# Delta-rule outputs made by channel instead of by token in a hybrid decoder layer

### Which function is being tuned?

```python
h = rmsnorm(x, norm_in_w)                         # x: 2048 x 1024 per core
qkv, z_g, b_g, a_g, gate_b, gate_c, h_c, z_c = split(h @ w_in)
q, k, v = split(silu(causal_depthwise_conv4(qkv)))    # 8 heads x 128
q = l2norm(q) * 128 ** -0.5; k = l2norm(k)
beta = sigmoid(b_g); g = -exp(A_log) * softplus(a_g + dt_bias)
# per head: S_t = a_t S_{t-1} (I - beta_t k_t k_t^T) + beta_t k_t v_t^T ; o_t = q_t S_t
o = gated_delta_rule_chunked(q, k, v, g, beta)
o = rmsnorm(o, gdn_norm_w) * silu(z_g)            # the norm is per head, over 128
y_c = gate_b * (causal_depthwise_conv3(gate_c * h_c) + conv_b) * silu(z_c)
out = rmsnorm(x + concat(o, y_c) @ w_out, final_norm_w)
```

### What does the change do?

The output products swap their operands: the state and the solved rows are the weights, and bank 7 collects the outputs with channels on partitions. Z is projected by channel as well. The mean square per token, now a sum over partitions, is made by products of a 128x128 matrix of ones with the squares of the outputs and with the scaled squares of q (which stand for the l2norm of q), summed in one PSUM bank; the sum appears on every partition, and its logarithm and exponential are taken on 128x512. `Ob`, the query gram `QQ`, the turns `TU` and their eviction are gone; VectorE writes `mixT`. Declarations of tiles and semaphores, and the waits of SyncE and GpSimd (now on `mix_ok`), are cut; the conversion that fills `onesr` once is in the diff.

```diff
@@ -25,12 +25,12 @@
 PROJ = {"k": 0.0, "q": 3.2, "v": 10.8}
 CONV = {"k": 6.4, "q": 8.6, "v": 17.6}
 Z_AT = 14.0
-TURN_K, GRAM, QQ_AT, TURN_V = 11.0, 12.0, 17.2, 26.5
+TURN_K, GRAM, TURN_V = 11.0, 12.0, 26.5
 WINDOW = 25.0
 SOLVE, BACK, SPREAD = 21.5, 37.5, 45.0
 INV = {"Q": 49.1, "QT": 49.7, "Q2": 52.1, "QU": 52.7, "Q2T": 54.7, "Q2W": 56.9, "Q4T": 57.5, "Q4W": 60.3}
 SCAN, TILE = 60.0, 5.0
-OUT_AT, TURN_O = 87.4, 90.0
+NORM_AT, OUT_AT = 81.9, 87.4
 T_CONV = NU * T + 100.0
 T_OUT = T_CONV + 128 * 2.0 + 10.0
 
...
@@ -59,13 +59,12 @@
         for s in "kqv":
             uses.append((o + PROJ[s], o + PROJ[s] + 4.1, ("P" + s, n)))
             uses.append((o + CONV[s], o + CONV[s] + 3.2, ("C" + s, n)))
-        uses.append((o + Z_AT, o + Z_AT + 4.5, ("Z", n)))
+        uses.append((o + Z_AT, o + Z_AT + 4.2, ("Z", n)))
         uses.append((o + TURN_K, o + TURN_K + 1.5, ("KT", n)))
         uses.append((o + GRAM, o + GRAM + 3.4, ("G0", n)))
         uses.append((o + GRAM + 0.4, o + GRAM + 4.2, ("G1", n)))
-        uses.append((o + QQ_AT, o + QQ_AT + 1.8, ("QQ", n)))
         uses.append((o + TURN_V, o + TURN_V + 1.6, ("VT", n)))
-        uses.append((o + TURN_O, o + TURN_O + 1.2, ("TU", n)))
+        uses.append((o + NORM_AT, o + NORM_AT + 4.2, ("N", n)))
         for i, at in INV.items():
             uses.append((o + at, o + at + 1.6, (i, n)))
     for m in range(32):
...
@@ -602,13 +598,11 @@
                 yield from conv("q")
                 yield from projection("v")
                 key = ("Z", n)
-                for tt in range(4):
-                    for c in range(8):
-                        yield T * n + Z_AT + 0.11 * (8 * tt + c)
-                        if tt == 0 and c == 0:
-                            wait_free(pe, key)
-                        i = pe.matmul(bank(key)[:, tok(tt)], lhsT=hT[:, c, tok(4 * tb + tt)], rhs=w[:, c, 384:512],
-                                      start=(c == 0), stop=(c == 7))
+                for c in range(8):
+                    yield T * n + Z_AT + 0.4 * c
+                    if c == 0:
+                        wait_free(pe, key)
+                    i = pe.matmul(bank(key)[:, :], lhsT=w[:, c, 384:512], rhs=hT[:, c, blk(tb)], start=(c == 0), stop=(c == 7))
                 filled(key, i)
                 yield from conv("v")
 
...
@@ -632,12 +626,6 @@
                         i = pe.matmul(bank(key)[:, jj * 256:(jj + 1) * 256].rearrange("p (a n) -> p a n", a=2),
                                       lhsT=kq[:, r, 0, j], rhs=kq[:, r, :, j], start=True, stop=True)
                     filled(key, i)
-                yield T * n + QQ_AT
-                key = ("QQ", n)
-                wait_free(pe, key)
-                for j in range(4):
-                    i = pe.matmul(bank(key)[:, tok(j)], lhsT=kq[:, r, 1, tok(j)], rhs=kq[:, r, 1, tok(j)], start=True, stop=True)
-                filled(key, i)
                 yield T * n + TURN_V
                 key = ("VT", n)
                 wait_read(pe, ("Cv", n))
...
@@ -711,22 +699,23 @@
                         pe.wait_ge(qc_ok, n + 1)
                         if n:
                             pe.wait_ge(read[7], n)
-                    pe.matmul(PB[7][:, tok(j)], lhsT=qc[n % 3][:, tok(j)], rhs=s[:], start=True, stop=False)
-                    i = pe.matmul(PB[7][:, tok(j)], lhsT=AQ[:, r, j, :], rhs=yv[j % 2][:], start=False, stop=True)
+                    pe.matmul(PB[7][:, tok(j)], lhsT=s[:], rhs=qc[n % 3][:, tok(j)], start=True, stop=False)
+                    i = pe.matmul(PB[7][:, tok(j)], lhsT=yv[j % 2][:], rhs=AQ[:, r, j, :], start=False, stop=True)
                 i.then_inc(full[7], 1)
 
-            def turn(n):
-
-                yield T * n + TURN_O
-                key = ("TU", n)
-                pv = bank(key)[:, 0:256].bitcast(BF16)
-                pe.wait_ge(ob_ok, n + 1)
+            def norms(n):
+
+                yield T * n + NORM_AT
+                key = ("N", n)
                 wait_free(pe, key)
-                for j in range(4):
-                    i = pe.transpose(out=pv[:, tok(j)], in_=ob[:, j, :], identity=identb[:])
-                filled(key, i)
-
-            play(decays(), *[f(n) for n in range(NU) for f in (project, gram, invert, scan, turn)])
+                if n == 0:
+                    pe.wait_ge(onesr_ok, 1)
+                pe.wait_ge(q2_ok, n + 1)
+                pe.matmul(bank(key)[:, :], lhsT=onesr[:], rhs=q2[:], start=True, stop=False)
+                pe.wait_ge(o2_ok, n + 1)
+                filled(key, pe.matmul(bank(key)[:, :], lhsT=onesr[:], rhs=o2[:], start=False, stop=True))
+
+            play(decays(), *[f(n) for n in range(NU) for f in (project, gram, invert, scan, norms)])
 
             for c in range(8):
                 n = NH + c
...
@@ -829,15 +818,15 @@
                 wait_full(act, ("Cq", n))
                 if n >= 4:
                     act.wait_ge(qc_ok, n - 3)
+                    act.wait_ge(q2_ok, n - 3)
                 taken(("Cq", n), act.activation(out=kq[:, r, 1, :], in_=bank(("Cq", n))[:, :], func=AF.Silu))
                 yield T * n + PROJ["v"] + 3.3
                 shifted("v")
                 yield T * n + Z_AT + 3.8
                 wait_full(act, ("Z", n))
                 if n >= 4:
-                    act.wait_ge(ob_ok, n - 3)
-                taken(("Z", n), act.activation(out=zs[:, 4 * r:4 * r + 4, :].rearrange("p a n -> p (a n)"),
-                                               in_=bank(("Z", n))[:, :], func=AF.Silu))
+                    act.wait_ge(read[7], n - 3)
+                taken(("Z", n), act.activation(out=zs[:, r, :], in_=bank(("Z", n))[:, :], func=AF.Silu))
                 yield T * n + CONV["v"] + 2.3
                 wait_full(act, ("Cv", n))
                 if n:
...
@@ -848,20 +837,21 @@
 
 
                 h = slice(4 * (n % 4), 4 * (n % 4) + 4)
-                o = slice(4 * ((n - 3) % 4), 4 * ((n - 3) % 4) + 4)
                 yield T * n + WINDOW if n >= 0 else 12.0
                 if 0 <= n < NU:
                     act.wait_ge(nk_ok, 4 * (n + 1))
                     own.up(act.activation(out=sk[:, h], in_=nk[:, h], func=AF.Ln, bias=EPS))
                 if n >= 3:
-                    act.wait_ge(mo_ok, n - 2)
-                    own.up(act.activation(out=ro[:, o], in_=mo[:, o], func=AF.Ln))
+                    wait_full(act, ("N", n - 3))
+                    if n >= 4:
+                        act.wait_ge(mix_ok, n - 3)
+                    taken(("N", n - 3), act.activation(out=rn[:], in_=bank(("N", n - 3))[:, :], func=AF.Ln, bias=128.0 * EPS * EPS))
                 if 0 <= n < NU:
                     own.wait(act)
                     act.activation(out=sk[:, h], in_=sk[:, h], func=AF.Exp, scale=0.5).then_inc(sk_ok, 1)
                 if n >= 3:
-                    own.wait(act)
-                    act.activation(out=ro[:, o], in_=ro[:, o], func=AF.Exp, scale=-0.5).then_inc(ro_ok, 1)
+                    wait_read(act, ("N", n - 3))
+                    act.activation(out=rn[:], in_=rn[:], func=AF.Exp, scale=-0.5).then_inc(rn_ok, 1)
                 if n + 1 < NU:
                     act.wait_ge(td_ok, n + 2)
                     if n >= 1:
...
@@ -888,20 +878,17 @@
                     wait_chain_full(act, n, j, 1)
                     act.wait_ge(pk_ok, n + 1)
                     act.mul(out=yv[j % 2][:], in_=PB[b][:, 0:128], mul=pk[:, 4 * r + j:4 * r + j + 1]).then_inc(read[b], 1)
+                yield T * n + SCAN + 19.2
+                if n:
+                    wait_full(act, ("N", n - 1))
+                act.wait_ge(full[7], n + 1)
+                act.activation(out=o2[:], in_=PB[7][:, :], func=AF.Square, scale=128.0 ** -0.5).then_inc(o2_ok, 1)
                 yield T * n + SCAN + 20.0
-                act.wait_ge(read[7], n + 1)
-                for j in range(4):
-                    act.activation(out=junk2[:, j, :], in_=Ob[:, j, :], func=AF.Square,
-                                   accum_out=so[:, 4 * r + j:4 * r + j + 1]).then_inc(osq_ok, 1)
-
-            def turned(n):
-                hd, tg = divmod(n, 4)
-                yield T * n + TURN_O + 0.6
-                wait_full(act, ("TU", n))
-                taken(("TU", n), act.mul(out=mixT[:, hd, blk(tg)], in_=bank(("TU", n))[:, 0:256].bitcast(BF16), mul=gnw[:, 0:1]))
-
-            play(*[window(n) for n in range(-1, NU + 3)], *[f(n) for n in range(NU) for f in (project, invert, scan, turned)])
-
+                act.activation(out=q2[:], in_=kq[:, r, 1, :].bitcast(F32), func=AF.Square, scale=(128.0 * EPS) ** 0.5).then_inc(q2_ok, 1)
+
+            play(*[window(n) for n in range(-1, NU + 3)], *[f(n) for n in range(NU) for f in (project, invert, scan)])
+
+            act.wait_ge(mix_ok, NU)
             for n in range(32):
                 a = n % 2
                 for i4, (dst, func) in enumerate(((Csb, AF.Copy), (None, None), (Bsb, AF.Copy), (szc, AF.Silu))):
...
@@ -931,6 +918,8 @@
```

(64 more changed lines are left out.)

### Where does the old version spend its time?

How to read it: one execution, slowest core, us unless ns; L and a number is a source line. 1 busy time by engine, 2 the same in 40 slices (tenths; PEclk the granted TensorE clock), 3 DMA queues, 4 the chain that set the end, 5 groups by cost and what they waited for, 6 DMA issues and landing times.

```text
span 1281.1 us, 25381 instructions; the slowest of 8 cores (1257.8 to 1281.1 us)
## 1 busy us (share of the span) xinstructions
PE 1049.7 (82%) x6277; PEld 687.9 (54%) x6277; DVE 647.6 (51%) x1925; ACT 571.5 (45%) x1314; POOL 549.8 (43%) x1389
## 2 busy tenths in 40 slices
PE   1278878878868869887888887886679999999997
PEld 0255666656656647665666665665534444444443
DVE  2544545656546655655664664554434434433433
ACT  3644445645645555564654654563322222222221
POOL 0106645655655564565664564465024343331000
PEclk9998979989989997998997998897579999999999
DMA  9501131131130130021112103112066223301553
GB/s 207 152 25 35 31 56 28 31 55 35 34 55 24 35 64 23 25 52 38 31 37 54 34 23 56 35 25 49 3 128 103 34 34 52 49 1 55 148 161 115
DMA packets 73964, 71.39 MB, mean 56 GB/s; under 512 B 38976, under 2 KB 56160, under 8 KB 73824
## 3 DMA queue, kind: packets, MB, share of 16 engines
q1 hardware_dynamic: 54032, 48.75, 13.6%
q0 software_dynamic: 19792, 21.01, 11.0%
HBM read 71.80 MB, written 18.94 MB: 71 GB/s over the span
## 4 chain that ended last, share of the span: by engine, by line
PE 49%; DMA 13%; issue 12%; DVE 11%; ACT 10%; SPq 4%; DVEq 1%; ACTq 0%; POOL 0%; POOLq 0%
PE p_pb L739 17%; PE p_pb L754 9%; PE p_pb L656 6%; DMA scr_uv<-s_UVb 5%; PE p_pb L583 4%; PE p_pb L596 4%; DVE s_Xf L1019 3%; DMA s_UVc<-scr_uv 3%; DMA scr_x<-s_Xf 2%; SPq L390 2%; PE p_pb L703 2%; PE p_pb L632 2%; DMA s_xt<-x 1%; ACT L855 1%; ACT L827 1%
## 5 line engine op out<-in xcount | busy, mean ns | idle before, releaser
L583 PE MATMUL p_pb<-s_hT,s_wbuf 128*128 128x512 bf16 x768 | 237.9, 402 | 0.0
L739 PE MATMUL p_pb<-s_hT,s_wbuf 128*128 128x512 bf16 x1024 | 223.2, 381 | 0.0
L483 POOL TENSOR_TENSOR s_tw<-s_Xb,s_UVb 32x15 f32<-32x15 f32 (+7 forms) x480 | 139.7, 291 | 120.0 <-DMA s_Xb<-scr_x 67.4
L486 POOL TENSOR_TENSOR s_UVb<-s_UVb,s_tw 32x15 f32<-32x15 f32 (+7 forms) x480 | 149.0, 310 | 69.8 <-POOL s_tw L483 1.8
L739 PEld LDWEIGHTS p_pb<-s_hT,s_wbuf 128*128 128x128 bf16 x1024 | 100.7, 98 | 122.1 <-issue 2.7
L703 PE MATMUL p_pb<-s_zt,s_W 128*128 128x128 f32 x128 | 45.2, 353 | 111.4 <-DVE s_zt L1093 96.1
L890 ACT ACTIVATE s_yv<-p_pb,s_pk 128x128 fp32r<-128x128 f32 x128 | 47.8, 373 | 165.6 <-PE p_pb L703 165.6
L703 PEld LDWEIGHTS p_pb<-s_zt,s_W 128*128 128x128 f32 x128 | 26.8, 210 | 141.7 <-issue 141.7
L528 POOL TENSOR_TENSOR s_acc<-s_Bsb,s_acc 128x512 f32<-128x512 f32 x32 | 40.4, 1262 | 129.1 <-DVE s_xp L1147 129.1
L610 PE MATMUL p_pb<-s_wbuf,s_hT 128*128 128x128 bf16 x1024 | 90.1, 223 | 0.0
L583 PEld LDWEIGHTS p_pb<-s_hT,s_wbuf 128*128 128x128 bf16 x768 | 65.0, 102 | 45.9 <-issue 12.1
(11 more groups left out here) (161 smaller groups left out, 2359.2 us busy)
## 6 DMA issues: line engine op xcount, KB each, us to landing
s_wbuf<-wsg POOLq DMA_DIRECT2D x16, 1024.0 KB, 9.7
s_xt<-x SPq DMA_DIRECT2D x16, 512.0 KB, 9.2
s_Grow<-scr_g SPq DMA_DIRECT2D x32, 256.0 KB, 3.3
scr_x<-s_Xf SPq DMA_DIRECT2D x32, 256.0 KB, 2.0
s_xr<-x SPq DMA_DIRECT2D x16, 512.0 KB, 5.5
y<-s_yt SPq DMA_DIRECT2D x16, 512.0 KB, 3.6
s_wo<-wout POOLq DMA_DIRECT2D x4, 1024.0 KB, 23.2
s_Xb<-scr_x SPq DMA_DIRECT2D x128, 8.0 KB
```

The lines of the kernel that those rows point to most:

```text
L483: own.up(pool.tensor_tensor(out=tw[:, 0:i, i:16], in0=x[:, 0:i, i:i + 1].to_broadcast([32, i, 16 - i]), in1=u[:, i:i + 1, i:16].to_broadca ...
L486: own.up(pool.tensor_tensor(out=u[:, 0:i, i:16], in0=u[:, 0:i, i:16], in1=tw[:, 0:i, i:16], op=ALU.subtract))
L583: i = pe.matmul(bank(key)[:, :], lhsT=w[:, c, col[s]:col[s] + 128], rhs=hT[:, c, blk(tb)], start=(c == 0), stop=(c == 7))
L739: i = pe.matmul(bank(key)[:, :], lhsT=wbuf[n % 2][:, ch, col:col + 128], rhs=hT[:, ch, blk(tb)], start=(ch == 0), stop=(ch == 7))
```

### How long did it take before?

| what | value |
|---|---|
| median of three executions | 1278.79 us (1276.13 to 1317.29) |
| profiled execution | 1282.61 us, span 1281.1 us of the slowest core |
| TensorE (PE) busy over the span | 1049.7 us, 82% |
| VectorE (DVE) / ScalarE (ACT) / GpSimd (POOL) busy | 647.6 / 571.5 / 549.8 us |
| 0 to 95 us (norm of the input, turns) | PE 36.15 us busy |
| 95 to 735 us (units) | PE 525.26, DVE 365.39, ACT 343.96, POOL 361.54 us busy; granted clock 0.92 |
| 735 to 1000 us (last units, first short-convolution groups) | PE 214.66, DVE 130.01, ACT 114.81, POOL 113.23 us busy; granted clock 0.85 |
| 1000 to 1281 us (short convolution, output projection) | PE 273.61 us busy; granted clock 1.00 |

### What did the forecast say?

In-order queues holding up scan and gram were taken to pace the eight-head stage. The chain's -0.85 us, about -1.0 us a unit with relief, gave -32 us over 32 units, and perhaps 3 us at scan end: 1245 us, range 1220 to 1275.

### Did it help?

The kernel now needs 0.87% more time.

The changed kernel takes 1287.68 us in the median of eight executions, the kernel before 1277.88 us, also over eight (the 1278.79 us above are its first three). The ratio is 1.0087, with a 95% interval of 1.0053 to 1.0121: a little slower, where 1245 us was forecast.

What follows compares the result with a forecast made beforehand.

Steps and rivals of the forecast that it cites:

- The sum on the chain: Eight-head stage, per unit: -0.94 us query-square reads, -0.71 us turned-output eviction, +0.8 us wider norm functions; about -0.85 us.
- a little relief: VectorE's queue in the eight-head stage: some relief, taking the chain's -0.85 us to about -1.0 us a unit.
- The step that failed: ScalarE's window: the norm's logarithm and exponential on 128x512 add 0.8 us to the chain; no term for TensorE's clock.
- even or slightly lighter: TensorE's work: drops the query gram (0.7 us a unit) and four turns, gains two products of about 0.5 us.
- The way it might end slower: Window waiting for a TensorE product holds ScalarE's evictions one more microsecond a unit: about 1311 us; over 2% slower, chance 0.09.
- The end of the scan: End of the scan: the last outputs need no turning, perhaps 3 us saved.

### Why was the prediction wrong?

**The cause of the loss.** The changed kernel takes the logarithm and the exponential of the norm on 128x512 inside ScalarE's window (the stretch behind a table load in which it takes logarithms and exponentials), ahead of an eviction (`yv`, a copy out of PSUM) that TensorE waits for. That puts `yv` 0.67 us later (4.11 us behind the table load in place of 3.44), TensorE idles there for 1.39 us in the median in place of 0.91, and its granted clock falls to 0.50, which is 1.2 GHz in place of 2.4, for 3.4 to 10.2 us close behind the wait in 10.9 of 18 ordinary units. Before, 2.5 of 18 had a half clock, and 0.75 of them at this place (means of the eight cores; ordinary are units 4 to 27 but for the last of each head, which waits 3 to 9 us at another product and falls in both kernels). With these two functions moved behind `yv`, all work kept, the kernel took 1247.88 us, 2.6% less than before the change; with them where the change put them, 1287.68 us.

**The sum on the chain: half right.** The prediction reckoned a gain of 1.0 us a unit: 0.94 us of VectorE's reads of the query squares and 0.71 us of the eviction of the turned outputs gone, 0.8 us of window added, and a little relief. At full clock the unit went from 23.14 to 22.69 us, a gain of 0.45 us. With the norm's two functions moved behind `yv` it is 22.11 us: the change without its longer window is worth 1.03 us a unit, not the 1.65 us of the two items, and the window takes 0.58 us back. So the window was priced nearly right, and the removed work too high. Both items were taken as on the chain in every unit, from two units of the trace: the eviction stands in both, the reads in the second alone. From 300 to 720 us, which is 17 units, the chain before passes the eviction 13 times and the reads 4 times.

**The step that failed: TensorE's clock.** The prediction took every microsecond of the window as a microsecond of delay and put the clock's part at nothing, without a reason; it counted TensorE only as "even or slightly lighter". In the changed kernel the half clock costs 1.46 us a unit, against 0.20 us before. That 1.26 us swallowed the 0.45 us gained, and the ordinary unit became 0.81 us longer (24.15 us in place of 23.34). Two runs show that the wait does this, and not the new products. In the kernel before, with two unused exponentials of 128x384 in the window and the products as they were, 10.5 of 18 ordinary units fell to half clock (four cores; 2.0 on the same cores without the exponentials), and it took 1325.84 us: the 0.8 us of the window alone, over 32 units, would be 26 us, and it lost 3.39%, or 43 us. In the changed kernel, with eight unused products put into the wait, 0.9 of 18 fell, and it took 1271.49 us.

The Trainium skill, "TensorE: Matmul & The Clock Gate", Part 1 (The HAM clock gate), states that a monitor sets the array's clock by how busy the engine has been recently, to one of two rates. By that rule the trace agrees: 0.50 behind a wait of 1.76 us in one unit, and 1.00 again after 6.8 us of gapless work.

**Where the 40 us went.** The changed kernel and the same kernel with the norm behind `yv` lie 39.8 us apart. The mean ordinary unit differs by 1.72 us (24.15 - 22.43), which over 24 such units is 41 us. Of the 1.72 us, 0.58 us is delay, the difference at full clock, and 1.14 us is the clock. So about a third of what the position of the two functions costs is delay, and two thirds are clock. The split is an estimate, since units at full clock could differ from the others in more than the clock; the kernel with the filled wait bears it out: with the window as long, its mean unit is 22.96 us, 1.19 us less than the changed kernel's.

**The way it might end slower** named this very window: that it would wait for a product of TensorE and hold ScalarE's next evictions, which would make about 1311 us. The place was right and the mechanism was not. In the changed kernel ScalarE waited for that product 2.7 us in all, in three of 32 units (on the slowest core). The window was longer by its own work, and the cost came through TensorE's clock.

**The end of the scan: right.** About 3 us were forecast, because the last outputs need no turning. From the last product into the state to the first product of the short convolution (the chain in time order, before and then after):

```profile
933.85 0.46 PE p_pb L708
...
940.11 69.97 PE p_pb L739 x315
```

```profile
942.83 0.44 PE p_pb L696
...
946.49 12.38 PE p_pb L728 x49
```

it takes 6.26 us before and 3.66 us after, 2.6 us less. TensorE as "even or slightly lighter" held too: 1039.7 us busy against 1049.7, though part of it ran at half clock.

**What stays open.** Waits of nearly the same length don't always bring the clock down: of two neighbouring units of the changed kernel, one fell behind a wait of 1.76 us and the next, with 1.78 us, stayed at full clock. Over its 144 ordinary units the wait's length doesn't tell them apart: its median is 1.35 us in those that fell and 1.41 us in the others. So it is shown that the longer window makes far more units fall, through TensorE's wait; what decides in a single unit was not tested.

### What carries over to other kernels?

Where an in-order engine stands between two table loads, put work that nobody waits for soon behind the eviction that TensorE waits for: here that order alone was worth 3.1%. Price a longer wait of TensorE twice, once as delay and once as clock, since here the clock was the larger part; look at the granted clock stretch by stretch, and at products that the change didn't touch, since a product that got slower by itself (501 to 630 ns) is a sign of it. Work taken off the queues can be lost again where a wait grows: here 1.03 us a unit was taken off, and the unit got 0.81 us longer.

### What did the runs show of the hardware that was not expected?

One longer wait of TensorE in a unit of 23 us was enough to bring the granted clock to 0.50 in more than half of the ordinary units: with a median wait of 1.39 us in 10.9 of 18, and of 1.70 us in 10.5 of 18, where with 0.91 us it was 2.5 of 18. No single length divides the units of the changed kernel, whose waits of 0.9 to 1.8 us lie on both sides. Eight products of no use in each unit (1.47 us in the one shown) kept the clock up and made the kernel 16 us faster than the changed kernel.
